# The level step of the merged recurrence-and-decode run, later in each turn

**Profile.** One profiled execution on the slowest core, in us unless ns is written; L12 is line 12 of the kernel. 1 busy time (PEld: TensorE's weight loads), 2 busy tenths in 40 slices (PEclk: granted clock), 3 DMA queues, 4 the chain that ended last, 5 costly groups with the idle time before them and its releaser, 6 DMA issues.

```text
span 1220.4 us, 30115 instructions
## 1 busy us (share of the span) xinstructions
PE 1197.9 (98%) x12037; PEld 1118.1 (92%) x12037; DVE 882.0 (72%) x1660; ACT 582.0 (48%) x1086; POOL 102.5 (8%) x248
## 2 busy tenths in 40 slices
PE   9999999999999999999999999999999999999998
PEld 8999999999999999997666666599999999999998
DVE  6889848847959899746675676645789748838944
ACT  6354424524534344527776766634254425414534
POOL 1000000000013000001312522123000000000000
PEclk9999999999999999999999999999999999999999
DMA  8133333223334454366999997623133333233322
GB/s 213 52 87 104 113 95 101 87 90 104 96 98 156 127 134 104 105 242 205 326 347 371 360 363 249 227 89 86 53 99 102 103 95 105 87 107 83 96 79 74
DMA packets 195634, 177.39 MB, mean 145 GB/s; under 512 B 11921, under 2 KB 157874, under 8 KB 195250
## 3 DMA queue, kind: packets, MB, share of 16 engines
q1 hardware_dynamic: 194338, 171.93, 44.8%
q0 software_dynamic: 1104, 3.67, 0.9%
q10 hardware_dynamic: 64, 0.02, 0.0%
HBM read 164.42 MB, written 11.16 MB: 144 GB/s over the span
## 4 chain that ended last, share of the span: by engine, by line
PE 87%; DVE 5%; issue 3%; ACT 2%; SPq 2%; DMA 1%; POOL 0%; ACTq 0%; DVEq 0%
PE ps L2405 37%; PE ps L2267 33%; PE ps L1076 3%; PE ps L1161 2%; PE ps L2497 2%; SPq L672 2%; PE ps L1176 1%; PE ps L834 1%; PE ps L1001 1%; PE ps L1021 1%; PE ps L1041 1%; PE ps L2513 0%; DMA w_raw<-in_w_in_mix 0%; DMA gain_rows<-in_norm_final 0%; PE ps L982 0%
## 5 line engine op out<-in xcount | busy, mean ns | idle before, releaser
L2405 PE MATMUL ps<-b_lo,z_hi 128*128 128x272 f32 x1232 | 357.8, 290 | 0.0
L2405 PE MATMUL ps<-b_hi,z_lo 128*128 128x272 f32 x1008 | 290.6, 288 | 0.0
L2405 PE MATMUL ps<-b_hi,z_hi 128*128 128x272 f32 x1008 | 290.2, 288 | 0.0
L2405 PEld LDWEIGHTS ps<-b_lo,z_hi 128*128 128x128 f32 x1232 | 231.2, 188 | 0.0
L2405 PEld LDWEIGHTS ps<-b_hi,z_hi 128*128 128x128 f32 x1008 | 190.1, 189 | 0.0
L2405 PEld LDWEIGHTS ps<-b_hi,z_lo 128*128 128x128 f32 x1008 | 189.8, 188 | 0.0
L2562 ACT ACTIVATE w_hi<-w_raw 128x1536 fp32r<-128x1536 f32 (+2 forms) x48 | 74.7, 1556 | 161.8 <-PE ps L2267 161.8
L2267 PE MATMUL ps<-g_hi,w_hi 128*128 128x272 f32 x704 | 148.0, 289 | 0.3 <-DVE g_lo L2906 0.3
L2267 PE MATMUL ps<-g_lo,w_hi 128*128 128x272 f32 x704 | 147.6, 288 | 0.0
L2267 PE MATMUL ps<-g_hi,w_lo 128*128 128x272 f32 x704 | 146.7, 287 | 0.0
L3038 DVE SCALAR_TENSOR_TENSOR xT<-ps,xT 128x544 f32<-128x544 f32 x70 | 47.4, 718 | 97.9 <-PE ps L2267 97.9
(11 more groups left out here) (443 smaller groups left out, 2437.9 us busy)
## 6 DMA issues: line engine op xcount, KB each, us to landing
w_raw<-in_ffn_w_in SPq DMA_DIRECT2D x87, 512.0 KB, 5.0
d_keys<-in_cache_k SPq DMA_DIRECT2D x128, 256.0 KB, 5.6
d_values<-in_cache_v SPq DMA_DIRECT2D x124, 256.0 KB, 6.4
w_raw<-in_ffn_w_out SPq DMA_DIRECT2D x48, 384.0 KB, 3.6
w_raw<-in_w_in_mix SPq DMA_DIRECT2D x28, 512.0 KB, 4.8
w_raw<-in_ffn_w_out SPq DMA_DIRECT2D x16, 256.0 KB, 2.9
w_raw<-in_w_out_mix SPq DMA_DIRECT2D x8, 512.0 KB, 5.8
x_scratch<-xT SPq DMA_DIRECT2D x1, 2176.0 KB, 7.8
```

Source lines behind the costliest of these rows:

```text
L2405: mm = pe.matmul(bank(out), w[j][:, a, k * P:(k + 1) * P], x, start=(k == 0 and n_pass == 0 and not more), stop=(k == KB - 1 and n_pass == ...
```

**Starting point.**

| what | value |
| --- | --- |
| median of 3 runs | 1223.08 us (1221.3 to 1223.83) |
| profiled execution, span | 1220.4 us |
| TensorE busy | 1197.9 us, 98% |
| VectorE busy | 882.0 us, 72% |
| ScalarE busy | 582.0 us, 48% |
| GpSimd busy | 102.5 us, 8% |
| granted TensorE clock, mean | 1.000 |
| 553 to 670 us: TensorE busy | 109.99 of 117.00 us |

**Task.**

```python
# HGRN2, 4 heads of 128x128 state: scores within a chunk carry a decay between positions
a_cum = jnp.cumsum(lfb, axis=2)
diff = a_cum[:, :, :, None, :] - a_cum[:, :, None, :, :]
decay = jnp.where(causal, jnp.exp(jnp.where(causal, diff, 0.0)), 0.0)
scores = jnp.einsum('bhtd,bhsd,bhtsd->bhts', qb, kb, decay)
o = einsum('bhts,bhsv->bhtv', scores, vb) + einsum('bhtd,bhdv->bhtv', qb * jnp.exp(a_cum), s_prev)
# attention of the sample tokens over 2048 cached positions in pages of 128, 8 sequences
s_past = jnp.einsum('bqhd,bkhd->bhqk', qf, k_past) + cq[..., None] + suffix[:, :, None, :]
p = jax.nn.softmax(jnp.concatenate([s_past, s_new], axis=-1), axis=-1)
o = jnp.einsum('bhqk,bkhd->bqhd', p[..., :p_len], v_past) + ...
```

**Modification.** In each turn TensorE issues the level products after the keys' transposes and after the products of scores and values, no longer first. VectorE issues its level step after the sample states' updates of the turn, the maxima of decode and attention and the copy of keys, no longer right behind the state sums. No instruction is added or taken away, and the work of turns without a level step keeps its order.

```diff
@@ mix_tensor
             for x in range(TURNS):
-                levels_tensor(pe, x)
                 keys_tensor(pe, x)
                 if x == 0:
                     pe.wait_ge(drained, 2 * P_MIX_OUT)
@@
                 if x != 3:
                     rows_tensor(pe, x)
                 products_tensor(pe, x)
+                levels_tensor(pe, x)
                 if x == 3:
                     rows_tensor(pe, x)
                 late_rows_tensor(pe, x)
@@ mix_vector
             for x in range(TURNS):
                 state_sums_vector(dve, x)
-                levels_vector(dve, x)
                 fox_lo_vector(dve, x)
                 fox_scale_vector(dve, x)
                 if x < KV_AT:
@@
                 maxima_vector(dve, x)
                 fox_max_vector(dve, x)
                 keys_vector(dve, x)
+                levels_vector(dve, x)
                 fox_vector(dve, x)
                 if x >= KV_AT:
                     states_vector(dve, x)
```

**Effect.** Change in run time: +0.29%.

The kernel became slower: 1225.73 us (median of 5 runs, 1224.64 to 1227.48) against 1221.51 us (5 runs), a ratio of 1.0029 with a 95% interval of 1.0017 to 1.0042, so 2 to 5 us and most likely 3.5 us. The kernel before stands here with the median of five runs; with two runs more it went from 1223.08 to 1221.51 us. The profiled execution has a span of 1222.4 us.

What follows compares the result with a forecast made beforehand. TensorE was taken to bound the stretch with level turns, busy 109.99 of 117.00 us, with transfers close behind. A gain of 3.3 us less 0.9 us lost made 2.4 us gained: 1220.7 us, range 1216.5 to 1225.0.

Steps and rivals of the forecast that it cites:

- The gain of the earlier maxima: VectorE's maxima, ahead of the level step, start 1.09 us earlier, transposes too; three level turns before 607 us, 3.3 us gained.
- The loss behind the level step: Level products arrive about 1.6 us later, so VectorE's state sums and decode shift end later; 0.3 us on three heads, 0.9 lost.
- VectorE's standstill: VectorE's waits for level products, 19.2 us in all; partly filled by the change, but off the path, counting for nothing.
- The way to the other side: VectorE's later level step and head updates become last wait in most of 32 level turns, 4.8 us, giving 1225.5; slower 0.16.

**Why the prediction was wrong.**

**The outcome.** A gain was forecast, to 1220.7 us; the kernel took 1225.73 us, 0.29% more (0.17 to 0.42%). The main cause is that TensorE now makes the level products in the middle of a turn, so that VectorE, which runs its program in order, stands still at its level step (24.2 us in all, 19.2 before) and everything behind that step is late: a head's inverse root, the low part of the new tokens' probabilities, and the sums and maxima of the next turn. ScalarE's key copies stand behind those, and TensorE's next transposes behind the copies. With only the products moved back ahead of the scores' and values' products, 0.9 us earlier in a quick turn, and VectorE's new order kept, the kernel took 1222.72 us, a ratio of 1.0001 (0.9992 to 1.0010): the loss hangs on that place. In the profiled run VectorE began no other work in the 3.16 us for which it stood before its level step of turn 20, while TensorE was busy for all of them. The Trainium skill, "Trainium Architecture — The Big Picture", section "Inside one NeuronCore", says that each engine has its own instruction stream and that they synchronize only through semaphores, and the trace agrees.

**The gain of the earlier maxima (three times 1.09 us).** This is the step that failed. VectorE's decode maxima were to start earlier in three turns (5, 13 and 17) in which the chain of waits went through them. The prediction took the 1.09 us between the level step and the maxima, read in one turn, as the time by which the maxima and the transposes move. That holds only if VectorE comes to the turn as early as before. It comes later, since the previous turn's level step now ends later. Counted from the start of the turn's transposes, the maxima start 0.67 us earlier in turn 13, but 0.37 us later in turn 5 and 1.09 us later in turn 17 (and 0.84 us later in turn 21). In the transposes the kernel was never more than 0.43 us ahead, at turn 15, and nothing was left at turn 16. With only VectorE's level step moved, and TensorE's products left first in the turn, the maxima did start 1.1 to 1.7 us earlier in their turns (in turns 13, 17 and 21 they start 0.87, -0.40 and 2.01 us after the transposes, against 1.93, 1.30 and 3.34 us before), and even so the kernel took 1225.32 us, 0.22% more: in its trace the level products, first in the turn, wait for VectorE (5.4 us of the weight loads' time, none before).

**The loss behind the level step (0.9 us).** Work that stands behind the late products was to end some tenths later in three heads. The mechanism was named, but only for a head's state sums and the decode shift, and with products 1.6 us later; in quick turns the level step began 1.9 to 2.0 us later. What was late in the chain between turns 15 and 18 was the inverse root of a head's norm and the low part of the new probabilities, and there alone the kernel lost 2.3 us. With these two put ahead of the level step the kernel took 1224.15 us, 1.0011 (1.0002 to 1.0020); with the whole level step last, 1224.40 us, 1.0015 (1.0006 to 1.0024). Both are probably better than the full change, but neither is clear of it, and with the inverse root alone put ahead it took 1225.39 us, no less that could be told. So how much of the loss in the timed runs each of these items carries isn't shown. None of the three is back at the old time; whether the lateness of the next turn's sums and maxima or the clock keeps them from it is open.

**The clock.** The prediction had no term for it. In the profiled run TensorE's clock fell to half for 3.4 us right behind 5.9 us in which it had been busy for 3.80 us, which cost about 0.9 us. Over the timed runs the mean granted clock was 0.9976 with the change, against 0.999 of the kernel before, so at most 0.0014 of 1222 us, 1.7 us, of the loss comes in this way. The one timed run of the changed kernel that had 1.000 still took 1225.66 us, and with only VectorE's level step moved the mean was 0.9995 and the kernel 0.22% slower, which speaks against the clock as the main cause. It may be what was left where the root and the low part were put ahead: there the mean was 0.9972, which is worth at most 0.0019 of 1222 us or 2.3 us, and the kernel was only 1.3 us slower than before. The kernel that came back to the old time had 0.9991; what the earlier products gave it back directly and what through the clock wasn't separated.

**VectorE's standstill (19.2 us, "off the path and counts for nothing").** It grew to 24.2 us. The sum itself says little: with the level step last in VectorE's turn it was 16.4 us, and the kernel still took 0.15% more. The standstill costs nothing where it is followed by work that nobody waits for. Here it was moved from the start of a turn, where only the level step itself was at stake, to a place ahead of work that is waited for.

**The way to the other side (1225.5 us).** The words were close: VectorE's later work becomes the last wait. That the time was right to 0.2 us is luck. The sum was 2.4 us above a kernel before of 1223.08 us, and the medians came out 4.2 us apart (3.5 us by the ratio) above one of 1221.51 us. It wasn't 0.15 us in each of 32 turns either, but jumps of about 1.5 us at few places. Slower was given a chance of 0.16.

**What stays open.** The profiled spans differ by 2.0 us only, the timed medians by 4.2 us. Which executions were profiled accounts for that: the one with the change is the fastest of its five (1224.64 us), 1.1 us under their median, and the one before, by the 2.2 to 2.3 us that lie between span and time in the other runs, stands for about 1222.6 us, 1.1 us above its median. How the loss behind 610 us divides between the states' sums and the next maxima wasn't separated.

**What to carry to other kernels.**

Moving an instruction group ahead in one engine's order gains the time printed between the two only if the engine reaches that place as early as before; follow it around one whole turn of the loop. When a producer moves later, list what stands behind the consumer's wait in the consumer's order, including the start of the next turn, and ask of each item who waits for it. Two halves of a reordering can each cost and still not add up (TensorE's products moved alone 1.46%, VectorE's level step moved alone 0.22%, both together 0.29%), so they have to be judged, and tried, together; the best of the six orders tried beside it was only as fast as the old one.

**What the runs showed of the hardware.**

TensorE stops in the midst of groups of equal instructions, where the trace shows nothing that it waits for ("issue"). The chain of the kernel before:

```profile
619.72 0.52 PE ps L1076 x12
620.24 1.50 issue
621.74 0.34 PE ps L1076 x4
...
626.78 0.26 PE ps L834 x3
627.04 1.22 issue
628.25 0.45 PE ps L834 x25
```

and of the kernel with the products between transposes and scores:

```profile
626.55 0.27 PE ps L1076 x4
626.82 1.25 issue
628.07 0.90 PE ps L1076 x12
```

The stop at 627.04 us and that at 626.82 us are in different groups, but both stand behind the same number of TensorE's weight loads (5,879, counted from the start of the trace), and most of the others lie about 125 or a multiple of it apart (5,379, 5,754, 5,879, 6,253, 6,379, 6,505). 125 loads with their matmuls are 250 instructions. The page of the profile has a queue of the kind "instruction":

```profile
q8 instruction: 89, 1.46, 0.5%
```

that is 1.46 MB in 89 packets, 16.4 KB each. By this the stops are waits for the next block of instructions while the data queues are full (DMA share 0.91). The packets' own times in the traces bear it out: in all eight, every gap of over 0.45 us between two weight loads of one group from 553 to 765 us ends 1.2 to 1.6 us behind the landing of a packet of this queue (the packet that landed at 626.86 us in the kernel before stands ahead of the end of its stop at 628.25 us). No run changed the instruction stream's length or the data queues' load to test it. The Trainium skill, "Runtime: NRT & Kernel Launch", section "Instruction fetch mechanics", states blocks of 16 KiB or 256 instructions, with which the packets and the spacing agree, and that crossing a block boundary is mostly hidden, which isn't so here. Between 553 and 765 us these gaps add up to 6.9 us in the trace before (six) and 2.8 us in the trace after (four), each counted from start to start. Where TensorE waits for a semaphore anyway, a block may arrive in that time, so stops and waits would partly replace each other. That would mean that the waits which the change added are larger than the 2.0 us by which the spans differ; this is not shown.
